# Down weights of an expert in one 4 MB transfer, gate and up columns read with a step of four

## The chip, the core and the metric

The kernel runs on one core of a Trainium2 chip. That core has five engines with instruction streams of their own: TensorE (PE in the rows, its weight loads PEld), VectorE (DVE), ScalarE (ACT), GpSimd (POOL) and SyncE (SP), which issues all the DMA transfers of this kernel. The metric is the device time of one execution in microseconds, the median of several runs.

## What is computed

One layer of an encoder on 272 tokens (16 learned ones ahead of 256) of width 2048: a convolution module, a layer norm, a mixture of 32 experts, and a layer norm again. Almost all of the change lies in the experts. The reference, cut to them:

```
def moe_ffn(h, router_w, router_b, w_gate, w_up, w_down):
    scores = jax.nn.sigmoid(h.astype(F32) @ router_w.astype(F32))
    ...                                   # two experts and their gates for each token
    def expert_block(args):
        xblk, e = args
        return (jax.nn.silu(xblk @ w_gate[e]) * (xblk @ w_up[e])) @ w_down[e]
    ...
    return jnp.zeros((T, D), h.dtype).at[stok].add(yb[dest] * sgate[:, None].astype(h.dtype))
```

D_MODEL is 2048 and EXPERT_FF is 512, all in 32-bit floats. So gate, up and down are 4 MB each, an expert has 12 MB, and the 32 experts have 384 MB that are read once each.

## The kernel before

First come the convolution and the router (to about 350 us of the profile), then the experts, four to a quad. All weights pass through `ring`, 12 slots of 1 MB (2048 numbers on each of 128 partitions) and two more behind them: gate in slots 0 and 1 (or the two behind), up in 2 and 3, the second halves of the two in 4 to 7, down in 8 to 11. SyncE issues the loads in the order of `LOADS` (L326): gate, up, gate, up, down, down, each of 2 MB with 16 KB for a partition. Each load first waits until the slots that it fills have been read: the gate's on `first_used`, the second gate's on `freed[7]`, the first half of the down weights on `freed[9]`, the second on `freed[11]` (`last_use`). `freed[9]` is raised after the second quarter of the down matmuls of the expert ahead, `freed[11]` after the last.

TensorE takes an expert with 64 token slots in this order:

- L1530: gate and up. The slots' activations `xgT` (128 rows by 64 columns) are the stationary operand and the weights in `ring` the moving one. A matmul covers 256 gate columns and the 256 up columns that belong to them. `hh` chooses the half of the 512 columns and with it the half of the array that the product goes to (64 of its columns each), so that two matmuls run side by side. The trace records 64 matmul instructions for an expert here: 4 (m) x 4 (c) x 2 (hh), and two for each 32-bit product.
- ACT's silu (L762) and DVE's product (L1126) make `mid`, 128 rows (half and slot) by 256 columns.
- Fillers: in every other expert L1442 adds the rows of the pair before into the tokens, in the last of a quad L1414 gathers the tokens of the next quad.
- L1570: two transposes of `mid`, whose columns are taken with a step of two, `mid[:, c::2]`, into `midT`. The step is there because a partition of the down weights holds two neighbouring rows (`c=2` in `wd_v`).
- L1596: the down matmuls, 32 recorded instructions, with a wait on `arrived[8]` ahead of the first half and on `arrived[10]` ahead of the second.

Experts 0 to 3 are written out with constants (`isinstance(n, int)`), experts 4 and on have counts in registers. The last expert's down weights come in four column blocks of 1 MB (`wd_end`, `end_down`, L1478), and its transposes take contiguous halves of `mid`.

Of the kernel before, what the change touches and what calls it, by code (L numbers as in the profile page):

```python
# [35 lines left out]
FF = 512  # L36
P = 128
KT = D // P
TT = SEQ // P
SLOTS = 64  # L40
# [10 lines left out]
QUAD = 4  # L51
# [19 lines left out]
def build(nc, xT_in, x_in, par_in, w1, w2, b2, ln1_g, ln1_b, ln2_g, ln2_b, rw_in, rb_in, wg, wu, wd, out):  # L71
# [5 lines left out]
    with ctx:  # L77
# [16 lines left out]
        ring = ring_xT[:, 0:(RING + 2) * 2048].rearrange("p (s n) -> p s n", n=2048)  # L94
# [28 lines left out]
        ident = sb("ident", [P, P])  # L123
# [46 lines left out]
        xgT = conv[:, :, :].rearrange("p k (i s) -> p k i s", i=QUAD)  # L170
# [3 lines left out]
        act_sb, mid = u[:, 0, 0:256], u[:, 1, 0:256]  # L174
        midT = par[:, 0:256].rearrange("p (c s) -> p c s", c=2)

        result = ring[:, 0:TT, :]
        wd_end = wd.rearrange("e (f p) n -> e p f n", p=P)

        ps = ctx.enter_context(nc.psum_tensor("ps", [P, 8, 512], f32))  # L180

# [135 lines left out]

        wg_v = wg.rearrange("e (g p c) n -> e g p (c n)", g=2, c=8)
        wu_v = wu.rearrange("e (g p c) n -> e g p (c n)", g=2, c=8)
        wd_v = wd.rearrange("e (f p c) n -> e f p (c n)", p=P, c=2)  # L320

# [61 lines left out]
        def _(sp):  # L385
# [41 lines left out]
            def expert_chunks(n, e, q, ends=False):  # L427
                for kind, a, s in LOADS:
                    if ends and kind == "down":
                        for c in (2 * a, 2 * a + 1):  # L430
                            sp.wait_ge(freed[last_use(kind, s)], n)
                            sp.dma_start(ring[:, 8 + c, :].rearrange("p (f n) -> p f n", f=4),
                                         wd_end[e, :, :, c * 512:(c + 1) * 512]).then_inc(arrived[8 + c], 16)
                        continue
                    if a == 1 and kind != "down" and q % 2 == 1:
                        s = {"gate": 6, "up": 4}[kind]
                    w_v = {"gate": wg_v, "up": wu_v, "down": wd_v}[kind]
                    src = w_v[ds(e, 1), a, :, :].rearrange("o p n -> (o p) n")
                    if (kind, a) == ("gate", 0) and in_advance(n):
                        continue  # L440
                    if (kind, a) == ("gate", 0) and not n_is_first(n):
                        odd = q % 2
                        sp.wait_ge(first_used, n)
                        s = RING if odd else 0
                        sp.dma_start(ring[:, s:s + 2, :].rearrange("p a n -> p (a n)"), src
                                     ).then_inc(arrived_odd if odd else arrived[0], 16)
                        continue
                    if in_halves(n) and kind != "down":
                        for half in range(2):
                            if (a, half) == (0, 1):  # L450
                                sp.wait_ge(first_used, n + 1)
                            else:
                                sp.wait_ge(freed[4 * a + 2 + half], n)
                            sp.dma_start(ring[:, s + half, :], src[:, half * 2048:(half + 1) * 2048]
                                         ).then_inc(arrived[s + half], 16)
                            if a == 0:
                                ahead = wg_v[ds(e + 1, 1), 0, :, :].rearrange("o p n -> (o p) n")
                                sp.dma_start(ring[:, half, :], ahead[:, half * 2048:(half + 1) * 2048]
                                             ).then_inc(arrived[half], 16)
                        continue  # L460
                    if n_is_first(n) and s < RAW:
                        low_made(sp, W_CHUNKS - RAW + s + 1)
                    elif n_is_first(n):
                        sp.wait_ge(w_used, W_CHUNKS - PARTS + (s - RAW) // 2 + 1)
                    elif (kind, a) == ("up", 0):
                        sp.wait_ge(first_used, n + 1)
                    else:
                        sp.wait_ge(freed[last_use(kind, s)], n)
                    sp.dma_start(ring[:, s:s + 2, :].rearrange("p a n -> p (a n)"), src).then_inc(arrived[s], 16)
# [768 lines left out]
        def _(pe):  # L1238
# [192 lines left out]
            def landed(s, n):  # L1431
                pe.wait_ge(arrived[s], 16 * (landed_before(s) + n) + 16)
# [33 lines left out]
            def end_down(c, n):  # L1466

                s = 8 + c
                landed(s, n if c % 2 == 0 else 0)
                if c < 2:  # L1470
                    pe.wait_ge(y_sb[0], n)
                    pe.wait_ge(y_sb[1], n)
                else:
                    pe.wait_ge(end_y[0], c - 1)
                    pe.wait_ge(end_y[1], c - 1)
                for f in range(4):
                    for g in range(2):
                        mm = nc.tensor.matmul(ps_y[g * SLOTS:(g + 1) * SLOTS, c % 2, 0:256],  # L1478
                                              midT[:, f % 2, (f // 2) * SLOTS:(f // 2 + 1) * SLOTS],
                                              ring[:, s, f * 512 + g * 256:f * 512 + (g + 1) * 256],  # L1480
                                              start=(f == 0), stop=(f == 3))
                mm.then_inc(end_ps, 1)
# [11 lines left out]
            def quad(i, ends=False, adds=None):  # L1494
                if adds is None:
                    adds = 16 * i - 8 if not ends else last_adds
                for q in range(QUAD):
# [11 lines left out]
                    for m in range(4):  # L1509
                        g, half = m // 2, m % 2  # L1510
                        s = 4 * g + half
                        odd = g == 0 and q % 2 == 1
                        pair_of = slice(s + 2, RING + s + 1, RING - 2) if odd else slice(s, s + 3, 2)
                        if in_halves(n) and half == 1:
                            if g == 1:
                                landed(s, 0)
                            landed(s + 2, 0)
                        elif in_advance(n) and m == 1:
                            landed(1, 0)
                        else:  # L1520
                            if odd:
                                pe.wait_ge(arrived_odd, 16 * (2 * i + q // 2) + 16)
                            else:
                                landed(4 * g, n if g == 1 else 2 * i + q // 2)
                            landed(4 * g + 2, n)
                        if q == 0:
                            pe.wait_ge(x_sb, 8 * i + 2 * m + 2)
                        for c in range(4):
                            for hh in range(2):
                                mm = nc.tensor.matmul(  # L1530
                                    ps_gu[hh * SLOTS:(hh + 1) * SLOTS, :].rearrange("p (a f) -> p a f", a=2),
                                    xgT[:, 4 * m + c, q, :],
                                    ring[:, pair_of, c * FF + hh * 256:c * FF + (hh + 1) * 256],
                                    start=(m == 0 and c == 0), stop=(m == 3 and c == 3))
                        if m == 1:
                            mm.then_inc(first_used, 1)
                        elif half == 1 or n_is_first(n):
                            mm.then_inc(freed[s + 2], 1)
                        if n_is_first(n) and m < 2:
                            if m == 0:  # L1540
                                pe.wait_ge(h_lo_s, 4)
                            gather(0, range(4 + 2 * m, 6 + 2 * m))
# [23 lines left out]
                    pe.wait_ge(mid_done, n + 1)  # L1566
                    wait(pe, midT_sb, n)
                    for c in range(2):
                        src = mid[:, c * P:(c + 1) * P] if ends and q == QUAD - 1 else mid[:, c::2]
                        mm = nc.tensor.transpose(ps_mid[:, c * P:(c + 1) * P], src, ident[:, :])  # L1570
                    mm.then_inc(midT_ps, 1)

                    if early:
# [16 lines left out]
                    wait(pe, y_sb[1], n)  # L1590
                    for f in range(4):
                        s = 8 + f
                        landed(8 + f // 2 * 2, n)
                        for nb in range(2):
                            for g in range(2):
                                mm = nc.tensor.matmul(ps_y[g * SLOTS:(g + 1) * SLOTS, nb, :],  # L1596
                                                      midT[:, f % 2, (f // 2) * SLOTS:(f // 2 + 1) * SLOTS],
                                                      ring[:, s, g * 1024 + nb * 512:g * 1024 + (nb + 1) * 512],
                                                      start=(f == 0), stop=(f == 3))
                        if f % 2 == 1:  # L1600
                            mm.then_inc(freed[s], 1)
# [49 lines left out]
```

## Time and profile before

| | |
|---|---|
| median of 3 runs | 1301.36 us (1300.79 to 1301.92) |
| span of the profiled execution | 1299.1 us |
| TensorE busy, share of the span | 1219.4 us, 94% |
| mean granted TensorE clock | 0.979 |
| DMA read | 460.02 MB, 356 GB/s over the span |
| transfers of 2 MB of gate, up, down | 62 each |

The profile shows one execution of 1299.1 us from the first to the last instruction, 2.3 us less than the median of the runs. Busy time of TensorE has to be read with care: matmuls are pipelined and overlap in the records, so the pitch from one stretch to the next tells more than the sum. A row of a group gives the busy time, the mean of one instruction in ns and the idle time ahead of it.

### The profile page before, as it was taken

How to read it: one execution, taken by the hardware profiler on the slowest of the kernel's cores; microseconds unless marked ns; L12 is line 12 of the kernel's file. 1: busy time of each engine (PE TensorE's matmuls, PEld its weight loads, DVE VectorE, ACT ScalarE, POOL GpSimd, SP SyncE). 2: the span in 40 equal slices, each digit the busy share in tenths (PEclk: the TensorE clock that was granted, in tenths of full speed). 3: DMA queues.
4: the chain of work that ended last, by engine and by line, in shares of the span. 5: the costliest groups of instructions: out<-in, count | busy, mean ns of one | idle time of the engine just before them, and what ended most of it. 6: DMA issues, size and time to landing. Idle time of an engine off the chain costs nothing.

```text
span 1299.1 us, 15942 instructions
## 1 busy us (share of the span) xinstructions
PE 1219.4 (94%) x6215; PEld 646.4 (50%) x6215; DVE 443.0 (34%) x880; ACT 296.1 (23%) x428; POOL 280.8 (22%) x112
## 2 busy tenths in 40 slices
PE   7999998999999999999899989989998998999895
PEld 7999997687644433343234334323433432343232
DVE  2899999911623121212022120202121121202016
ACT  4664565433610210020012002000200210020001
POOL 5998999487400000000000000000000000000001
PEclk8999998999999999999999999999998999999998
DMA  9965654255899999999999999999999999999993
GB/s 282 226 182 157 180 172 185 69 193 189 369 376 403 429 427 428 428 428 428 429 428 429 428 428 428 426 428 429 428 428 428 428 429 429 428 427 428 427 414 152
DMA packets 107774, 462.78 MB, mean 356 GB/s; under 512 B 9424, under 2 KB 77008, under 8 KB 80336
## 3 DMA queue, kind: packets, MB, share of 16 engines
q1 hardware_dynamic: 107728, 462.15, 88.7%
q8 instruction: 30, 0.49, 0.2%
q14 instruction: 16, 0.13, 0.0%
HBM read 460.02 MB, written 2.10 MB: 356 GB/s over the span
## 4 chain that ended last, share of the span: by engine, by line
PE 56%; DMA 27%; DVE 12%; ACT 2%; issue 2%; POOL 1%; SPq 1%; DVEq 0%; ACTq 0%
PE ps L1530 26%; DMA ring<-in_wu 26%; PE ps L1596 8%; DVE ps L871 8%; PE ps L1352 6%; PE ps L1249 6%; PE ps L1414 4%; PE ps L1442 3%; ACT conv L752 1%; POOL ring_r L537 1%; DMA ring<-in_xT 1%; PE ps L1294 1%; PE ps L1426 1%; PE ps L1478 1%; PE ps L1491 1%
## 5 line engine op out<-in xcount | busy, mean ns | idle before, releaser
L1530 PE MATMUL ps<-ring,conv 128*64 128x512 f32 x2048 | 460.3, 605 | 34.0 <-DMA ring<-in_wu 31.2
L1530 PEld LDWEIGHTS ps<-ring,conv 128*64 128x64 f32 x2048 | 150.7, 139 | 337.4 <-issue 302.7
L537 POOL TENSOR_TENSOR ring_r<-ring,ring_r 128x2048 fp32r<-128x2048 f32 x47 | 218.0, 4653 | 48.7 <-ACT ring_r L617 48.6
L1596 PE MATMUL ps<-ring,par 128*64 128x512 f32 x992 | 219.7, 595 | 4.6 <-DVE par L1131 4.6
L572 POOL TENSOR_TENSOR rstd<-mv,minus_half 128x1 f32<-128x1 f32 (+1 forms) x3 | 2.9, 955 | 950.4 <-DVE mv L1205 938.0
L1126 DVE TENSOR_TENSOR u<-u,ps 128x256 f32<-128x256 f32 x32 | 13.5, 422 | 446.0 <-ACT u L762 446.0
L871 DVE SCALAR_TENSOR_TENSOR ps<-u,par,ps 128x256 f32<-128x256 f32 x400 | 159.4, 480 | 4.8 <-ACT ps L664 4.8
L1249 PE MATMUL ps<-x_hi,ring_r 128*128 128x272 f32 x1024 | 136.4, 291 | 4.4 <-ACT x_hi L624 4.4
L1596 PEld LDWEIGHTS ps<-ring,par 128*64 128x64 f32 x992 | 68.5, 137 | 142.6 <-issue 135.3
L1249 PEld LDWEIGHTS ps<-x_hi,ring_r 128*128 128x128 f32 x1024 | 132.6, 191 | 4.5 <-ACT x_hi L624 4.5
L762 ACT ACTIVATE u<-ps 128x256 f32<-128x256 f32 x32 | 12.3, 383 | 452.8 <-PE ps L1530 452.8
L1154 DVE COPY y<-ps 64x1024 f32<-64x1024 f32 x31 | 38.0, 1227 | 225.2 <-PE ps L1596 225.2
L770 ACT ACTIVATE y<-ps 64x1024 f32<-64x1024 f32 x31 | 31.5, 1017 | 340.9 <-PE ps L1596 340.9
L1442 PE MATMUL ps<-y,pickT 128*128 128x512 f32 x224 | 107.5, 612 | 0.0
L617 ACT ACTIVATE ring_r<-ring 128x2048 fp32r<-128x2048 f32 x48 | 91.7, 1913 | 52.7 <-PE ps L1352 39.4
L1103 DVE TENSOR_TENSOR h<-h,ps 128x512 f32<-128x512 f32 x118 | 81.0, 687 | 25.2 <-PE ps L1442 22.7
L1249 PE MATMUL ps<-xT_r,ring_r 128*128 128x272 f32 x512 | 70.7, 290 | 1.5 <-DVE xT_r L840 1.5
L752 ACT ACTIVATE conv<-ps,bias_k,gain_k 128x256 f32<-128x256 f32 x128 | 63.2, 561 | 22.2 <-PE ps L1414 22.2
L1249 PEld LDWEIGHTS ps<-xT_r,ring_r 128*128 128x128 f32 x512 | 67.2, 191 | 1.8 <-DVE xT_r L840 1.8
L1352 PE MATMUL ps<-ring_r,xT_r 128*128 128x512 f32 x256 | 65.8, 395 | 1.5 <-POOL ring_r L537 1.0
L1442 PEld LDWEIGHTS ps<-y,pickT 128*128 128x128 f32 x224 | 35.3, 189 | 62.0 <-DVE h L1103 44.0
L1414 PE MATMUL ps<-pick,terms_r 128*128 128x256 f32 x256 | 54.5, 294 | 4.0 <-ACT conv L752 2.1
(196 smaller groups left out, 725.3 us busy)
## 6 DMA issues: line engine op xcount, KB each, us to landing
ring<-in_wg SPq DMA_DIRECT2D x62, 2048.0 KB, 17.2
ring<-in_wu SPq DMA_DIRECT2D x62, 2048.0 KB, 20.1
ring<-in_wd SPq DMA_DIRECT2D x62, 2048.0 KB, 15.7
ring<-in_w SPq DMA_DIRECT2D x48, 1024.0 KB, 6.2
ring<-in_wu SPq DMA_DIRECT2D x4, 1024.0 KB, 6.6
ring<-in_wg SPq DMA_DIRECT2D x4, 1024.0 KB, 6.2
ring<-in_wd SPq DMA_DIRECT2D x4, 1024.0 KB, 15.2
ring<-in_xT SPq DMA_DIRECT2D x2, 1088.0 KB, 10.6
```

Of the source, the lines that this page charges most:

```text
L537: nc.gpsimd.tensor_tensor(ring_r[:, lo_slot(c), :], ring[:, raw_slot(c), :], ring_r[:, hi_slot(c), :].bitcast(f32), ALU.subtract).then_inc ...
L617: nc.scalar.activation(ring_r[:, hi_slot(c), :], ring[:, raw_slot(c), :], ACT.Copy).then_inc(w_hi, 1)
L752: ins = nc.scalar.activation(xgT[:, k, :, :].rearrange("p i s -> p (i s)"), ps_x[:, b % 2, k % 2 * 256:(k % 2 + 1) * 256], ACT.Identity, s ...
L871: nc.vector.scalar_tensor_tensor(out=dst, in0=u[:, tile % 2, k:k + SEQ], scalar=par[:, at + 5 + k:at + 6 + k], in1=dst, op0=ALU.mult, op1= ...
L1103: nc.vector.tensor_tensor(part, part, ps_add[:, k % 2, :], ALU.add).then_inc(added, 1)
L1154: nc.vector.tensor_copy(y[q % 2 * SLOTS:(q % 2 + 1) * SLOTS, 1024:2048], ps_y[SLOTS:P, :, :].rearrange("p b n -> p (b n)")).then_inc(y_sb[ ...
L1249: mm = nc.tensor.matmul(ps[:, bank, 0:LEN], w[:, k, :], x_part[:, k, :], start=(part == 0 and k == 0), stop=(part == 2 and k == KT - 1))
L1352: mm = nc.tensor.matmul(ps[:, 4 * t + nb, :], s_part[:, k, t * P:(t + 1) * P], ring_r[:, slot, nb * 512:(nb + 1) * 512], start=False, stop ...
L1414: mm = nc.tensor.matmul(ps_x[:, b % 2, kk * 256:(kk + 1) * 256], part[:, t, 2 * b + kk, :], pick[:, t, :, :].rearrange("p i s -> p (i s)") ...
L1442: nc.tensor.matmul(ps_add[:, k % 2, :], pickT[:, t, :], y[:, cb * 512:(cb + 1) * 512], start=True, stop=True).then_inc(add_ps, 1)
L1530: mm = nc.tensor.matmul(ps_gu[hh * SLOTS:(hh + 1) * SLOTS, :].rearrange("p (a f) -> p a f", a=2), xgT[:, 4 * m + c, q, :], ring[:, pair_of ...
L1596: mm = nc.tensor.matmul(ps_y[g * SLOTS:(g + 1) * SLOTS, nb, :], midT[:, f % 2, (f // 2) * SLOTS:(f // 2 + 1) * SLOTS], ring[:, s, g * 1024 ...
```

## The change

The down weights of experts 4 to 30 come in one transfer of 4 MB instead of two of 2 MB. A partition then holds four neighbouring rows of the matrix, 32 KB in one piece. It is issued once all four slots are free (`DOWN_END` is 11), and TensorE waits once for the whole. So that the rows of `midT` fit the rows that a partition now holds, the moving operand of the gate and up matmuls takes every fourth column of a row: `b` chooses two of four, `n` steps over 128 columns at a distance of four numbers, that is 16 bytes. The product then stands in `mid` in blocks, and the transposes read 128 contiguous columns. The matmuls stay as many and as large as they were. Experts 0 to 3 take the step too, with loads of 2 MB, whose rows are grouped to match. The last expert's blocks hold four neighbouring rows for a partition, with pieces of 2 KB as before.

```
-        wd_end = wd.rearrange("e (f p) n -> e p f n", p=P)
+        wd_end = wd.rearrange("e (p f) n -> e p f n", p=P)
...
-        wd_v = wd.rearrange("e (f p c) n -> e f p (c n)", p=P, c=2)
+        wd_v = wd.rearrange("e (p f c) n -> e f p (c n)", p=P, c=2)
+        wd_whole = wd.rearrange("e (p c) n -> e p (c n)", p=P)
...
+                    if kind == "down" and not isinstance(n, int):
+                        if a == 0:
+                            sp.wait_ge(freed[DOWN_END], n)
+                            sp.dma_start(ring[:, s:s + 4, :].rearrange("p a n -> p (a n)"),
+                                         wd_whole[ds(e, 1), :, :].rearrange("o p n -> (o p) n")
+                                         ).then_inc(arrived[s], 16)
+                        continue
...
-                landed(s, n if c % 2 == 0 else 0)
+                landed(s, (n, 0, QUAD, 0)[c])
...
+                                w_cols = ring[:, pair_of, c * FF:(c + 1) * FF].rearrange(
+                                    "p a (n b) -> p a b n", b=4)[:, :, 2 * hh:2 * hh + 2, :]
                                 mm = nc.tensor.matmul(
-                                    ps_gu[hh * SLOTS:(hh + 1) * SLOTS, :].rearrange("p (a f) -> p a f", a=2),
-                                    xgT[:, 4 * m + c, q, :],
-                                    ring[:, pair_of, c * FF + hh * 256:c * FF + (hh + 1) * 256],
+                                    ps_gu[hh * SLOTS:(hh + 1) * SLOTS, :].rearrange("p (a b n) -> p a b n", a=2, b=2),
+                                    xgT[:, 4 * m + c, q, :], w_cols,
...
-                        src = mid[:, c * P:(c + 1) * P] if ends and q == QUAD - 1 else mid[:, c::2]
-                        mm = nc.tensor.transpose(ps_mid[:, c * P:(c + 1) * P], src, ident[:, :])
+                        mm = nc.tensor.transpose(ps_mid[:, c * P:(c + 1) * P], mid[:, c * P:(c + 1) * P],
+                                                 ident[:, :])
...
-                        landed(8 + f // 2 * 2, n)
+                        if isinstance(n, int):
+                            landed(8 + f // 2 * 2, n)
+                        elif f == 0:
+                            landed(8, n)
```

SyncE's stream in the loop over quads, from an expert's second gate half to the next expert's first, before:

```order
L469 DMA ring<-in_wg 128x4096
L469 DMA ring<-in_wu 128x4096 [waits freed7]
L469 DMA ring<-in_wd 128x4096 [waits freed9]
L469 DMA ring<-in_wd 128x4096 [waits freed11]
L445 ISA [waits first_used]
L445 DMA ring<-in_wg 128x4096
```

And with the change:

```order
L477 DMA ring<-in_wg 128x4096
L477 DMA ring<-in_wu 128x4096 [waits freed7]
L439 DMA ring<-in_wd 128x8192 [waits freed11]
L453 ISA [waits first_used]
L453 DMA ring<-in_wg 128x4096
```

The load that waited for `freed9` is gone, its bytes go with the one that waits for `freed11`, and nothing else in the stream has moved.

TensorE's down matmuls of a quad's first expert, in the same loop, before:

```order
L1596 MATMUL ps<-ring,par 64x512 [waits y_sb_dve,arrived8,y_sb_act,midT_sb]
L1596 MATMUL ps<-ring,par 64x512 x3
L1596 MATMUL ps<-ring,par 64x512 [waits arrived8]
L1596 MATMUL ps<-ring,par 64x512 x3
L1596 MATMUL ps<-ring,par 64x512 [waits arrived10]
L1596 MATMUL ps<-ring,par 64x512 x3
```

And with the change:

```order
L1608 MATMUL ps<-ring,par 64x512 [waits y_sb_dve,arrived8,y_sb_act,midT_sb]
L1608 MATMUL ps<-ring,par 64x512 x15
```

The wait on `arrived10` is gone, and the first of the sixteen matmuls waits for all 4 MB. The gate and up matmuls stand in the same order and number in both, since the step of four is inside the instruction.

## Rows read from the trace of the kernel before

**Rows 1.** The page: 40 slices of the clock, the DMA share and its rate.
```profile
PEclk8999998999999999999999999999998999999998
DMA  9965654255899999999999999999999999999993
GB/s 282 226 182 157 180 172 185 69 193 189 369 376 403 429 427 428 428 428 428 429 428 429 428 428 428 426 428 429 428 428 428 428 429 429 428 427 428 427 414 152
```
**Rows 2.** Two quads: length, busy us by engine, clock, DMA share and rate.
```profile
561.55:679.02 117.47, 110.81 (x495) 42.14 (x494) 21.16 (x32) 13.47 (x25) 0.00 (x0) 0.99 1.01 428
1032.24:1149.74 117.50, 110.82 (x495) 42.17 (x494) 21.15 (x32) 13.54 (x25) 0.00 (x0) 0.99 1.01 429
```
**Rows 3.** Waits of TensorE, whole span: us in total, times, longest.
```profile
PE ps L1530 <- DMA ring<-in_wu: 31.2, 17, 3.5
PE ps L1596 <- DVE par L1131: 4.6, 9, 0.5
```
**Rows 4.** Chain that ended last, in order of time: start, us, what.
```profile
462.70 13.76 PE ps L1530 x64
476.46 3.82 PE ps L1442 x8
480.52 3.63 PE ps L1442 x8
484.14 7.02 PE ps L1596 x32
491.16 13.76 PE ps L1530 x64
```
**Rows 5.** ScalarE by line and form: 1024 numbers read at 32 bytes, and contiguously.
```profile
L735 ACT ACTIVATE terms_r<-h 128x1024 fp32r<-128x1024 f32 x4 | 8.1, 2096 | 0.0
L696 ACT ACTIVATE ring<-conv 128x1024 f32<-128x1024 f32 x3 | 3.0, 1046 | 1.1 <-POOL conv L566 1.1
```
**Rows 6.** VectorE by line and form: 512 numbers at 128 bytes, and contiguously.
```profile
L907 DVE TENSOR_REDUCE row_sums<-pick_w 128x32 f32<-128x512 f32 x1 | 1.1, 1116 | 0.0
L1186 DVE TENSOR_TENSOR h<-h,ps 128x512 f32<-128x512 f32 x6 | 4.1, 687 | 2.4 <-PE ps L1491 2.4
```
**Rows 7.** TensorE's weight loads of transposes, by line: ns minimum/median/maximum.
```profile
L1570 PEld LDWEIGHTS ps<-ident,u x64: 140/197/223, 370.5 to 1268.4; 128*128 128x128 f32 x64
L1559 PEld LDWEIGHTS ps<-ident,pick_w x32: 137/140/149, 395.8 to 1267.3; 128*128 128x128 f32 x32
```
**Rows 8.** TensorE in order of time, matmuls of 512 contiguous columns: start, us.
```profile
262.74 1.09 PE L1352 MATMUL ps<-ring_r,s_lo 128*128 128x512 f32 x4
263.67 2.00 PE L1352 MATMUL ps<-ring_r,xT_r 128*128 128x512 f32 x8
265.50 1.09 PE L1352 MATMUL ps<-ring_r,s_lo 128*128 128x512 f32 x4
```
**Rows 9.** SyncE in order of time: an expert's down loads and the next gate.
```profile
928.08 3.77 SPq L469 DMA_DIRECT2D ring<-in_wd  x2
932.08 0.33 SPq L445 DMA_DIRECT2D ring<-in_wg  x1
```
**Rows 10.** DMA issues from 928 to 932.5 us: count, KB each, us to landing.
```profile
ring<-in_wd SPq DMA_DIRECT2D x2, 2048.0 KB, 14.2
ring<-in_wg SPq DMA_DIRECT2D x1, 2048.0 KB, 19.2
```
**Rows 11.** DMA issues of the whole span: a small transfer at the end.
```profile
out<-ring SPq DMA_DIRECT2D x8, 256.0 KB, 2.5
```

## The prediction

> **What bounds the kernel now.** I read the slices first. From the fourteenth on the DMA share is 9 and the rate 426 to 429 GB/s, up to the last two [rows 1]: the expert stage runs at the pace of the weights. Then two quads in full. A quad takes 117.5 us for 24 transfers of 2 MB, 4.9 us each, with a DMA share of 1.01. TensorE is busy for 110.8 us of that at a clock of 0.99 [rows 2]. So two limits lie side by side: 6.7 us in a quad, 6%, part them. The waits agree: TensorE waits 31.2 us in all for up weights, 17 times, and hardly for another engine [rows 3]. The chain of waits shows an expert at TensorE's own pace: 13.76 us of gate and up matmuls, 7.7 us of fillers, 7.02 us of down matmuls, and at once the next [rows 4].
>
> So little can be won behind the DMA, and what makes the gate and up matmuls more than 6.7/(4 x 13.76) = 12% longer makes TensorE the bound.
>
> **The pace that has to be held.** 64 recorded matmuls of 512 columns, two at a time on the two halves of the array, are 32 x 512 = 16,384 columns in 13.76 us: 0.840 ns for a column of each stream [rows 4]. With the change each column's number lies 16 bytes behind the one before, where four neighbours shared 16 bytes until now. Can the reader fetch one such number in 0.84 ns? No moving operand of before is read with a step, so the price is bounded by other readers.
>
> ScalarE is nearest in pace. Contiguous, it takes 1046 ns for 1024 numbers; at 32 bytes (rows of `h` taken with a step of eight) 2096 ns: 1.03 ns more for a number [rows 5]. VectorE takes 1116 ns for a sum over 512 numbers at 128 bytes and 687 ns for as many contiguous ones: 0.84 ns more [rows 6].
>
> TensorE's own reader, on the stationary side: the transposes at L1570 load 128 columns at a step of two numbers in 197 ns (the median; the minimum of 140 is the last expert, which reads contiguously), and L1559 does it contiguously in 140. That is 57/128 = 0.445 ns more for a column [rows 7]. If what costs time is the piece of 16 bytes, a column takes a quarter of a piece there when contiguous and half of one at a step of two; the difference, a quarter, is 0.445 ns, and a piece 1.78 ns. The moving side fits: from 262.74 to 265.50 us twelve matmuls of 512 contiguous columns start, 0.230 us each, 0.449 ns for a column and 1.80 ns for four [rows 8]. This reader was never seen to take 16 bytes in less, though this row alone doesn't show that it can't.
>
> **The sum.** I take 1.78 ns, since it is TensorE's own row and lies between the bounds that the other rows give. A column then costs 0.94 ns more, an expert 16,384 x 0.94 = 15.4 us, 32 experts 493 us. It lies wholly on the path: TensorE runs in order, and its fillers already fill the gaps. Back come the 31.2 us of waits for up weights, since the DMA is then ahead: 1299.1 + 493 - 31 = 1761 us of span, 1763 with the 2.3 us by which the median lies above the span. The ends: a pace exactly halved, by 0.84 ns as on VectorE, gives 32 x 13.76 - 31 = +409, 1710 us; ScalarE's 1.03 ns gives 16.9 x 32 - 31 = +509, 1810 us.
>
> The Trainium skill has a rule on this (SBUF — State Buffer, section on the DMA port swizzle, note on cachelines): lines of 16 bytes, and at least two hits on a line for full bandwidth. A step of four has one hit, so it speaks for this sum; the ScalarE row agrees. But the same note says that a stride of 4 in fp32 is still free, which would be the first rival below. No run here settles which reading holds for a moving operand.
>
> **The other parts.** Transposes: two loads per expert lose 57 ns each, 0.11 x 31 = 3.5 us at most, less because weight loads overlap matmuls; within the bounds. The down load: the first 2 MB are issued with the second, 3.4 us later (two issues within 3.77 us, of which the second takes 0.33 [rows 9]). The two land 14.2 us after issue, of which 4.9 is their own time, so 9.3 us of bytes are queued ahead [rows 10]; a delay of 3.4 us leaves the queue full. Behind the waiting load on SyncE stands only the next expert's gate, which waited for the second half before too. TensorE's single wait for 4 MB: the transfer lands about 9.3 - 3.4 + 9.8 = 15.7 us after the last down matmul of the expert before, and the next down matmuls start 13.76 us plus transposes or fillers after it, 16 to 21 us; no wait worth a figure, and where TensorE waits for up weights anyway none at all. With slower matmuls both get looser. Last expert: as many bytes in the same 2 KB pieces, 0. Larger pieces: the DMA share is already 1.01, and the best quad moves 429 GB/s against 428 [rows 2], 0.2% of some 920 us: 0 to 2 us, and nothing if TensorE is the bound.
>
> **Rivals.**
> *Step for free.* TensorE's moving reader gets a new 16 bytes every 0.84 ns, as it only has to give a 32-bit number every second cycle at this clock. For: with a step of two a column on the stationary side takes 0.449 + 0.445 ns by these rows, about twice the contiguous share [rows 7, 8]. That might be a halved pace whatever the step, and a halved pace, 0.89 ns, is nearly what these matmuls need (0.84); up to 12% slower would still hide. Against: ScalarE and VectorE need about 1.9 ns for a number far off, at different clocks, which looks like one price of the memory rather than a ratio of each engine. Then the DMA stays the bound: 1301.4 less 0 to 3, say 1300 us. This is the case on the other side, not slower; it decides at 0.94 ns a column.
>
> *Borders between transfers cost.* 256 KB land in 2.5 us [rows 11]; at 428 GB/s the bytes take 0.6, so 1.9 us are fixed. Were these paid at each border, 27 fewer would give 51 us, 1250 us. Against: the share of 1.01 has no such gaps. The Trainium skill (same page, section on the setup-cost knee) gives such a fixed cost, some 2 us a transfer, and advises the largest single one; with a queue kept full the trace shows it covered.
>
> *Dearer still.* If both halves' streams share one fetch, or each number is fetched twice for its two passes, a column costs 3.56 ns: 16,384 x 2.72 x 32 = 1426 us more, 2696 us.
>
> *Small loss.* The queue runs dry at the later issue, 27 times up to 3.4 us, at most 93 us: 1394 us; it decides when less than 3.4 us is queued, and 9.3 is. Or a price of a fifth to a third of the pace, most of it over the 12%: 32 x 13.76 x 0.2 = 88, less 31 to 53 of slack, 1340 us.
>
> **How the numbers follow.** Slower by the price of a piece 0.50, its own range 1710 to 1810. Free 0.33, which I split into 0.20 within 0.2% and 0.13 faster. Borders 0.02, dearer 0.08, small loss 0.07. A measurement of this kernel tells 0.2%, 2.6 us, from no change. So faster 0.15, same 0.20, slower 0.65. The range has to take in both main cases, 0.83: from 1297 (free, and all of the DMA's gain) to 1810. The small loss lies inside it.
>
> **What would show it.** Right: gate and up matmuls of 64 records in about 29 us instead of 13.8, a quad of about 172 us instead of 117.5, hence some 292 GB/s, and no wait of TensorE for up weights. Wrong: 13.8 us again, and quads of 117 us at 428 GB/s; then a 16-byte step costs the moving reader nothing at this pace. A quad with 13.8 us and a DMA share under 1 would show the later issue or the single wait.

## The result, and the profile after

The changed kernel takes 1732.88 us (median; 1731.73 to 1734.45), against 1301.07 us before in the same comparison. The ratio is 1.3319, with a 95% interval from 1.3303 to 1.3335. The forecast was 1763 us, in a range from 1297 to 1810 us.

The page of the kernel after, the slices of [rows 1], the chain by line, and the two costliest groups (`...` marks lines left out):

```profile
DMA  9856525756767776777667767876677678767762
GB/s 260 216 164 178 174 104 187 310 214 248 305 285 289 289 308 279 291 320 299 274 285 336 301 271 292 338 294 275 289 333 299 272 289 333 299 275 287 311 231 97
...
PE ps L1540 53%; PE ps L1608 13%; DVE ps L879 6%; PE ps L1450 6%; PE ps L1360 4%; PE ps L1257 4%; PE ps L1422 3%; ACT conv L760 1%; POOL ring_r L545 1%; DMA ring<-in_xT 1%; PE ps L1578 1%; PE ps L1434 0%; PE ps L1486 0%; PE ps L1465 0%; PE ps L1499 0%
...
L1540 PE MATMUL ps<-ring,conv 128*64 128x512 f32 x2048 | 927.6, 1079 | 0.0
L1540 PEld LDWEIGHTS ps<-ring,conv 128*64 128x64 f32 x2048 | 164.1, 154 | 724.3 <-issue 723.9
```

The same lines of the page before, the chain by line and the gate and up matmuls:

```profile
PE ps L1530 26%; DMA ring<-in_wu 26%; PE ps L1596 8%; DVE ps L871 8%; PE ps L1352 6%; PE ps L1249 6%; PE ps L1414 4%; PE ps L1442 3%; ACT conv L752 1%; POOL ring_r L537 1%; DMA ring<-in_xT 1%; PE ps L1294 1%; PE ps L1426 1%; PE ps L1478 1%; PE ps L1491 1%
...
L1530 PE MATMUL ps<-ring,conv 128*64 128x512 f32 x2048 | 460.3, 605 | 34.0 <-DMA ring<-in_wu 31.2
```

The expert stage no longer runs at the pace of the DMA: its rate falls from 428 to about 290 GB/s. In the chain that ended last, the up weights, 26% of the span before, are gone, and the gate and up matmuls (now L1540) have gone from 26% to 53%. One of them takes 1079 ns instead of 605 by the records, and it waits for nothing (0.0 us idle).

Where that time lies shows in the chain in order of time (start, us, what), the answer to [rows 4], from the first expert of a quad on:

```profile
861.77 28.80 PE ps L1540 x64
890.57 3.82 PE ps L1450 x8
894.39 0.22 PE ps L1578 x2
894.61 3.62 PE ps L1450 x8
898.23 7.02 PE ps L1608 x32
905.25 28.85 PE ps L1540 x64
```

Fillers and down matmuls take what they took: 3.82, 3.62 and 7.02 us, against 3.82, 3.63 and 7.02. The gate and up matmuls of an expert take 28.80 us instead of 13.76. For the 16,384 columns of each stream that is 1.758 ns a column instead of 0.840.

A whole quad, in one window of the kernel after (length, busy us of PE, PEld, DVE, ACT and POOL with their instructions, clock, DMA share, GB/s), against [rows 2]:

```profile
861.77:1031.58 169.81, 168.41 (x494) 43.32 (x490) 21.15 (x32) 13.51 (x24) 0.00 (x0) 1.00 0.72 297
```

169.8 us instead of 117.5, at a clock of 1.00, so the clock has no part in it. The work is the same, with 494 recorded matmuls here and 495 there.

### The profile page after: what moved, and what is told of

It reads as the page before. It is cut to its first block, busy times and chain, and to the rows that moved or that the text cites. A ratio compares the mean times of both kernels' runs of the same rounds, so it can differ in the third digit from the quotient of the medians.

```text
span 1729.9 us, 15891 instructions
## 1 busy us (share of the span) xinstructions
PE 1684.3 (97%) x6215; PEld 656.5 (38%) x6215; DVE 443.0 (26%) x880; ACT 295.7 (17%) x428; POOL 280.9 (16%) x112
## 4 chain that ended last, share of the span: by engine, by line
PE 86%; DVE 10%; ACT 1%; issue 1%; POOL 1%; DMA 1%; DVEq 0%; SPq 0%; ACTq 0%
PE ps L1540 53%; PE ps L1608 13%; DVE ps L879 6%; PE ps L1450 6%; PE ps L1360 4%; PE ps L1257 4%; PE ps L1422 3%; ACT conv L760 1%; POOL ring_r L545 1%; DMA ring<-in_xT 1%; PE ps L1578 1%; PE ps L1434 0%; PE ps L1486 0%; PE ps L1465 0%; PE ps L1499 0%
## 5 line engine op out<-in xcount | busy, mean ns | idle before, releaser
L1540 PE MATMUL ps<-ring,conv 128*64 128x512 f32 x2048 | 927.6, 1079 | 0.0
L1540 PEld LDWEIGHTS ps<-ring,conv 128*64 128x64 f32 x2048 | 164.1, 154 | 724.3 <-issue 723.9
L770 ACT ACTIVATE u<-ps 128x256 f32<-128x256 f32 x32 | 12.3, 384 | 877.7 <-PE ps L1540 877.7
```

Source lines behind the costliest of these rows:

```text
L1540: mm = nc.tensor.matmul(ps_gu[hh * SLOTS:(hh + 1) * SLOTS, :].rearrange("p (a b n) -> p a b n", a=2, b=2), xgT[:, 4 * m + c, q, :], w_cols ...
```

## The experiments

Theory: the moving operand costs TensorE's reader some 1.76 ns for every piece of 16 bytes that it touches, and this sets the pace once it comes to more than the 0.84 ns a column that these matmuls take when they read contiguously. Rivals: the 4 MB transfer has a part in the loss; any step slows the reader, whatever its size; the two streams of the two halves of the array get in each other's way.

### The step alone

The change without the 4 MB transfer, undone by taking this out (and the waits that belong to it):

```
-                    if kind == "down" and not isinstance(n, int):
-                        if a == 0:
-                            sp.wait_ge(freed[DOWN_END], n)
-                            ...
```

> The step of four for gate and up, with the down weights in two transfers of 2 MB for every expert (rows grouped so that they fit). Theory of the piece (each 16 bytes that the moving reader has to touch cost it about 1.76 ns, from the 28.8 us that an expert's gate and up matmuls take after the change): all of the loss is the step's, 28.8 us for an expert and 1733 us as after the change, within 0.3%. Rival, the later issue and the single wait for 4 MB cost a part: the time falls by up to 27 x 3.4 = 92 us, to 1640 us.

Measured: 1732.76 us, ratio 1.3315 to before (1.3293 to 1.3338), that is the time of the whole change. From this kernel's chain:

```profile
861.91 28.80 PE ps L1533 x64
```

The loss is the step's, and where TensorE is the bound the transfer's form changes nothing that can be measured. Nor does the price hang on the traffic of the DMA: in the kernel of the whole change the last expert's matmuls take 28.82 us, with 127 GB/s moved in that time, where a whole quad has 297.

### The 4 MB transfer alone

```
-                                w_cols = ring[:, pair_of, c * FF:(c + 1) * FF].rearrange(
-                                    "p a (n b) -> p a b n", b=4)[:, :, 2 * hh:2 * hh + 2, :]
+                                w_cols = ring[:, pair_of, c * FF + hh * 256:c * FF + (hh + 1) * 256]
...
```

> The 4 MB transfer alone, gate and up columns contiguous as before; the rows of the down weights then don't fit the columns, so the output is not the reference's, and the work is the same. Prediction's theory: the queue stays full and the DMA share was 1.01 already, so 0 to 2 us gained: 1299 to 1301 us. Rival, the later issue drains the queue: up to 92 us more, DMA share under 1 in the quads. Rival, a fixed cost at each border of transfers: up to 51 us less, 1250 us.

Measured: 1301.87 us against 1301.50, ratio 1.0010 (1.0001 to 1.0018). No gain. 27 borders fewer bring nothing, so the rival with a fixed cost at each border is refuted. The waits of TensorE in this kernel (us in total, times, longest), against [rows 3]:

```profile
PE ps L1539 <- DMA ring<-in_wu: 29.3, 18, 2.8
PE ps L1607 <- DMA ring<-in_wd: 6.3, 5, 1.4
```

The second row is new: the down matmuls now wait a little for the whole 4 MB. In the same run the queue runs low where the first whole transfer is issued, and less at some later ones. Windows of 2 us of this kernel, same columns as above:

```profile
460.00:462.00 2.00, 2.00 (x12) 0.71 (x10) 0.02 (x1) 0.02 (x1) 0.00 (x0) 1.00 0.83 352
462.00:464.00 2.00, 2.00 (x12) 0.66 (x10) 1.21 (x1) 1.00 (x1) 0.00 (x0) 1.00 0.92 279
464.00:466.00 2.00, 2.00 (x12) 0.63 (x10) 0.14 (x1) 0.00 (x0) 0.00 (x0) 1.00 0.59 246
```

The DMA share falls to 0.59. So the later issue and the single wait both leave their traces, but at this pace of TensorE they cost a tenth of a per cent together, not the 92 us of the rival.

### A step of two

The kernel before, with every second column, and with contiguous transposes to fit:

```
...
+                                if not (ends and q == QUAD - 1):
+                                    w_cols = w_cols.rearrange("p a (n b) -> p a b n", b=2)
...
```

> The kernel before with a step of two numbers (8 bytes) in the gate and up matmuls of experts 0 to 30, and contiguous transposes; loads as before. Theory of the piece: half a piece of 16 bytes for a column, 0.88 ns against the 0.84 that the matmuls need, 14.4 us for an expert, 2.6 us more in a quad, which the slack covers: 1301 us, within 0.3%. Rival, any step halves the reader's pace as four does: 28.8 us for an expert, 1733 us less the last expert's 15, 1718 us.

Measured: 1302.73 us, ratio 1.0009 (1.0001 to 1.0018). The chain in order of time of this kernel:

```profile
931.48 14.40 PE ps L1536 x64
960.56 14.43 PE ps L1536 x64
```

14.40 us, as the theory had it, and half of the 28.80 at a step of four. That is 0.879 ns for a column. "Any step" is refuted. It also settles what the transposes' loads [rows 7] left open: their 0.445 ns more for a column at a step of two could have meant a pace halved by any step. For these matmuls a step of two costs 5%, and a step of four 109%.

### A step of eight

Against the step alone:

```
-                                    "p a (n b) -> p a b n", b=4)[:, :, 2 * hh:2 * hh + 2, :]
+                                    "p a (n b) -> p a b n", b=8)[:, :, 4 * hh:4 * hh + 4, :]
...
```

> As the step alone, but with a step of eight numbers (32 bytes). The columns come in another order than the down weights' rows, so the output is not the reference's; the work is the same. Theory of the piece: one piece of 16 bytes for a column as with four, so 28.8 us for an expert and 1733 us. Rival, the price grows with the distance: twice the distance, up to twice the pace, 57 us for an expert and some 2650 us.

Measured once: 1751.25 us. From this kernel's chain:

```profile
870.02 29.38 PE ps L1533 x64
```

That is 1.793 ns for a column. Twice the distance costs 2% more than a step of four, not twice as much. Two, four and eight numbers give 0.879, 1.758 and 1.793 ns: the price doubles from two to four and is then nearly flat, which is what a piece of 16 bytes gives. With pieces of 8 bytes a step of two would be as dear as four, and with pieces of 32 bytes a step of eight twice as dear. The 2% the theory does not explain.

### One stream of two

Only the matmuls of one half of the array take the step:

```
...
+                                if hh == 0:
+                                    w_cols = ring[:, pair_of, c * FF:(c + 1) * FF].rearrange(
+                                        "p a (n b) -> p a b n", b=4)[:, :, 2 * hh:2 * hh + 2, :]
...
```

> Only the matmuls of one half of the array (hh = 0) take the step of four, the other half's read contiguously; the output is not the reference's. If each half's stream has a reader of its own, the stepping half sets the pace alone: 28.8 us for an expert, 1733 us. Rival, both streams share one reader, which needs 0.88 ns for a piece: 1.25 pieces for a pair of columns instead of two, 1.10 ns, 18.0 us for an expert; 32 x 4.3 us more than before less 31 to 53 us of slack, about 1390 us.

Measured once: 1742.24 us. TensorE in order of time (start, us), two lines of this kernel and, below them, the same view of the kernel with the whole change:

```profile
865.04 29.18 PE L1539 MATMUL ps<-ring,conv 128*64 128x512 f32 x64
894.15 3.89 PE L1443 MATMUL ps<-y,pickT 128*128 128x512 f32 x8
...
905.08 29.00 PE L1540 MATMUL ps<-ring,conv 128*64 128x512 f32 x64
```

29.18 us with one stream stepping and 29.00 with both, where a reader that serves the two in turn would have given 18.0. So the price of a pair is that of its slower stream and not the sum of the two, and a second stepping stream adds nothing. That the kernel is 0.5% slower than with both stepping was not expected and stays open.

### The step in an eighth of the matmuls

```
...
+                                if m == 0 and c < 2:
...
```

> The step of four only in an eighth of the gate and up matmuls (m = 0, c = 0 and 1); the output is not the reference's. It asks how much of the price the DMA covers. Each expert's matmuls get 15.06 / 8 = 1.88 us longer, 7.5 us in a quad. If the slack is TensorE's whole idle time (6.7 us in a quad by the windows, some 53 us in all), nearly all is hidden: 1301 to 1309 us. If it is the 31 us of recorded waits for up weights, as the prediction's sum had it: 60 - 31 = 29 us more, 1330 us.

Measured: 1313.26 us, ratio 1.0093 (1.0076 to 1.0110). From this kernel's chain:

```profile
379.83 15.62 PE ps L1539 x64
```

That is 1.86 us more for an expert, 59.5 us over 32 experts, of which 11.9 show in the time. So 47.6 us are hidden: neither 31 nor all. Where they are hidden is said below, with the slack.

### Two neighbours of every four, with the 4 MB transfer

A version that computes the same with the wide transfer and without touching a piece for each column: the two columns that lie side by side are read together, and the transposes take every second column of `mid` again.

```
-                                    "p a (n b) -> p a b n", b=4)[:, :, 2 * hh:2 * hh + 2, :]
+                                    "p a (n b) -> p a n b", b=4)[:, :, :, 2 * hh:2 * hh + 2]
...
-                        mm = nc.tensor.transpose(ps_mid[:, c * P:(c + 1) * P], mid[:, c * P:(c + 1) * P],
+                        mm = nc.tensor.transpose(ps_mid[:, c * P:(c + 1) * P], mid[:, c::2], ident[:, :])
```

> The 4 MB transfer with another order of columns: the moving operand takes two neighbours of every four (8 bytes of each 16), the product stands interleaved in mid, and the transposes take every second column as before the change. The work and the result are those of the kernel before. Theory of the piece: half a piece for a column, 14.4 us for an expert, covered by the slack, so 1299 to 1302 us. Rival, a jump in the pattern costs as much as a step of four: half of the columns jump, 21 us for an expert, 32 x 7.5 - 53 = 187 us more, about 1490 us.

Measured: 1307.36 us, ratio 1.0044 (1.0031 to 1.0057). From this kernel's chain:

```profile
465.07 14.40 PE ps L1540 x64
```

As the theory had it: two columns of a piece cost one piece, jump or no jump. But the time was expected 5 to 8 us lower. Where the first whole transfer is issued, windows of this kernel:

```profile
462.00:464.00 2.00, 2.00 (x12) 0.61 (x10) 0.00 (x0) 0.00 (x0) 0.00 (x0) 1.00 0.77 328
464.00:466.00 2.00, 2.00 (x12) 0.66 (x10) 0.89 (x1) 0.89 (x1) 0.00 (x0) 1.00 0.10 41
466.00:468.00 2.00, 2.00 (x10) 0.56 (x8) 0.34 (x1) 0.13 (x1) 0.00 (x0) 1.00 1.05 311
```

For two microseconds the DMA moves 41 GB/s: the queue is all but empty.

### The same pairs, with two transfers of 2 MB

Only the 4 MB branch is taken out of the version above, as in the first experiment.

> As the pairs with the 4 MB transfer (two neighbours of every four columns, 14.4 us for an expert), but the down weights in two transfers of 2 MB, the first issued as early as before the change. Theory: the 0.44% that the pairs with the whole transfer lost is the later issue, where TensorE is the bound and the queue runs dry (41 GB/s from 464 to 466 us there); with the earlier issue the queue stays full and the time is that of the step of two, 1302 to 1303 us, ratio to before 1.000 to 1.002. Rival, the interleaved reading itself costs: 1307 us again, 1.004.

Measured: 1303.55 us, ratio 1.0016 (1.0007 to 1.0025), as expected. The same place in this kernel:

```profile
462.00:464.00 2.00, 2.00 (x12) 0.58 (x9) 0.00 (x0) 0.00 (x0) 0.00 (x0) 1.00 1.05 442
464.00:466.00 2.00, 2.00 (x12) 0.67 (x10) 0.06 (x1) 0.07 (x1) 0.00 (x0) 1.00 1.02 418
```

The queue stays full. So the 4 MB transfer costs 0.3% once the gate and up matmuls are 5% slower, and 0.1% or nothing with contiguous reading. That the cause is the later issue is argued from these windows and not shown in its full size: the two profiled executions differ by 0.8 us only, where the medians differ by 3.8. No version measured here is faster than the kernel before.

## Why the prediction was right

**The bound and the mechanism.** The forecast case is the one that came, to which the prediction gave a chance of 0.50: the step makes TensorE the bound, and the DMA falls behind it. Its signs of being right all came: 28.80 us for an expert (about 29 forecast), 169.8 us for a quad (172), 297 GB/s (292), and no wait of TensorE for up weights. That the time lies in the stated range says little by itself, as 1297 to 1810 us took in the free step too. The time lies in the narrower range of this case as well, 1710 to 1810. The free step was refuted by the first result, and any gain from wider pieces or fewer borders by the run with the 4 MB transfer alone.

**The price of a column.** The sum took 1.78 ns from the weight loads of the transposes [rows 7]; 1.758 is measured, 1% off. 32 x 15.04 us (28.80 less 13.76) are 481 us, against 493 in the sum. The neighbours on ScalarE and VectorE [rows 5, 6] bounded it rightly from both sides, 1.87 and 1.68 ns a column.

**The slack that comes back, the term that was mis-sized.** The span grew by 1729.9 - 1299.1 = 430.8 us, so 481 - 430.8 = 50 us came back, not 31. The prediction took the waits recorded for up weights [rows 3]. The pitch of the quads gives more: without the step's 4 x 15.04 us, the quad after of 169.81 us holds 109.7 us of TensorE's work, and [rows 2] have 117.5. That is 7.8 us of slack in a quad that the DMA sets. Why the windows show 6.7 us of idle time, and the waits less still, no run shows.

The slack is not there in all eight quads. From the chain in order of time, three rows before and two after:

```profile
348.60 3.58 PE ps L1530 x16
491.16 13.76 PE ps L1530 x64
505.51 19.16 DMA ring<-in_wu
...
347.82 7.33 PE ps L1540 x16
565.59 28.82 PE ps L1540 x64
```

The matmuls of the first expert start at 348.60 us before and at 347.82 after, those of the sixth at 491.16 and at 565.59. Before, TensorE waits for up weights for the first time behind the sixth expert, on the load of the third row. From the first expert to the sixth, 142.56 us go by before and 217.77 after. The difference of 75.2 us is the price of five experts in full, 5 x 15.04: nothing came back there. The other 26 experts are 6.5 quads, and 6.5 x 7.8 us are 51 us, which fits the 50. The idle time of the windows gives 44 us over the same quads; its 53 us over all eight lie near the measured value by luck.

The step in an eighth of the matmuls fits too. There 1.86 us for each of the first six experts, 11.2 us, have to show, and 7.4 us more in a later quad still fit under 7.8; 11.9 us showed. With 51 for 31 and 481 for 493 the sum gives 1299.1 + 481 - 51 + 2.3 = 1731 us, against 1732.9 measured.

**The down transfer.** "A delay of 3.4 us leaves the queue full" did not hold at the first whole transfer. The row that it rested on, 14.2 us to landing [rows 10], is from the middle of the stage; in the kernel before, the down loads at 459 us land after 12.3 us, and there the delayed issue let the DMA share fall to 0.59. The 9.3 us also held the 1.9 us that the prediction found to be fixed in a transfer [rows 11]. By an estimate from these rows, 12.3 - 4.9 - 1.9 = 5.5 us of bytes are queued there. That is still more than 3.4 us, so why the share falls there all the same stays open in part. The wrong figure changed nothing in this result, as TensorE was the bound, but it is a step of the working that failed, and the transfer costs 0.3% in the version with pairs. The single wait for 4 MB, "no wait worth a figure", measured 6.3 us in all in the kernel with the transfer alone, beside 1.9 us fewer for the up weights.

**The transposes.** 57 ns a load were to go; the loads take 142 ns after instead of 197, 55 less, at no visible gain.

**The rule of the Trainium skill** (SBUF — State Buffer, section on the DMA port swizzle, note on cachelines). Its "need ≥2 hits per line" agrees with these runs to 5%: two hits on 16 bytes cost 0.879 ns a column against 0.840 contiguous, and one hit costs 1.758. The sentence of the same note that a stride of 4 fp32 is free does not hold for this moving operand: that stride is the first measured here that costs double. The fixed cost that the same page's section on the setup-cost knee gives for a transfer shows nowhere in a queue that is kept nearly full: the ratio is 1.0010 with 27 transfers fewer.

## What to carry to other kernels

A change that makes transfers wider by asking another engine for a strided operand has to be priced at that engine first: find the pace that the operand needs per element, and compare it with what any strided read in the trace costs. Read neighbours of 16 bytes together, in the order in which they lie, and put the permutation where few elements pass, here into the transposes. When two limits lie 6% apart, the recorded waits understate the slack: take it from whole rounds, and count only the rounds in which the other limit sets the pace.

## What the runs showed of the hardware

- The moving reader's price by step, in ns for a column of 32-bit numbers: 0.840 contiguous, 0.879 at two, 1.758 at four, 1.793 at eight. Reading two neighbours of every four, 8 bytes of each 16, costs as much as a step of two.
- Two matmuls that run side by side on the two halves of the array go at the pace of the slower stream: with one of the two stepping an expert took 29.18 us, with both 29.00 (same view).
- A queue kept full with transfers of 2 MB gained nothing from transfers of 4 MB: 1301.87 against 1301.50 us.
